# Attention with the keys on the partitions: the maximum subtracted inside the product, no transposes, no loop

**Trace summary.** One profiled execution on the slowest core, in us unless ns is written; L12 is line 12 of the kernel. 1 busy time (PEld: TensorE's weight loads), 2 busy tenths in 40 slices (PEclk: granted clock), 3 DMA queues, 4 the chain that ended last, 5 costly groups with the idle time before them and its releaser, 6 DMA issues. The chain is left out here.

```text
span 2479.4 us, 38165 instructions
## 1 busy us (share of the span) xinstructions
PE 2293.3 (92%) x14261; PEld 2105.2 (85%) x14261; DVE 1598.3 (64%) x2159; ACT 1221.5 (49%) x1956; POOL 1143.1 (46%) x626
## 2 busy tenths in 40 slices
PE   5999999999999999999969998989689995999998
PEld 5999999999999999999957777777578884888887
DVE  5566786767657667776548887888588872113222
ACT  4234653455533564345437887878578762220121
POOL 1455555545345545655437777777400003443420
PEclk9999999999999999999989999999899997999999
DMA  3334444465634444444352322321245525663332
GB/s 129 120 117 150 132 156 150 140 215 180 223 120 137 138 133 148 151 155 159 115 178 86 94 92 82 94 71 33 61 149 165 160 78 186 221 208 99 126 120 85
DMA packets 203457, 331.88 MB, mean 134 GB/s; under 512 B 10288, under 2 KB 96144, under 8 KB 203280
## 3 DMA queue, kind: packets, MB, share of 16 engines
q1 hardware_dynamic: 177712, 275.57, 34.2%
q10 hardware_dynamic: 25568, 54.01, 5.8%
HBM read 223.18 MB, written 106.37 MB: 133 GB/s over the span
## 5 line engine op out<-in xcount | busy, mean ns | idle before, releaser
L623 POOL TENSOR_TENSOR a_w_lo<-a_raw,a_w_hi 128x1024 fp32r<-128x1024 f32 (+1 forms) x152 | 394.3, 2595 | 321.6 <-ACT a_w_hi L960 321.4
L1082 PE MATMUL a_acc<-a_w_hi,a_act_hi 128*128 128x256 f32 (+1 forms) x1512 | 435.1, 288 | 11.2 <-DVE a_stage L794 8.5
L1083 PE MATMUL a_acc<-a_w_lo,a_act_hi 128*128 128x256 f32 (+1 forms) x1512 | 430.6, 285 | 0.0
L1084 PE MATMUL a_acc<-a_w_hi,a_act_lo 128*128 128x256 f32 (+1 forms) x1512 | 430.5, 285 | 0.0
L1082 PE MATMUL a_acc<-a_act_hi,a_w_hi 128*128 128x384 f32 x1120 | 381.7, 341 | 16.4 <-DVE a_stage L794 12.1
L1084 PE MATMUL a_acc<-a_act_hi,a_w_lo 128*128 128x384 f32 x1120 | 376.0, 336 | 0.0
L1083 PE MATMUL a_acc<-a_act_lo,a_w_hi 128*128 128x384 f32 x1120 | 375.8, 336 | 0.0
L1783 POOL TENSOR_TENSOR t_prob<-t_prob,t_rsum 128x1024 f32<-128x1024 f32 (+1 forms) x192 | 308.2, 1609 | 126.0 <-DVE t_rsum L1803 126.0
L960 ACT ACTIVATE a_w_hi<-a_raw 128x1024 fp32r<-128x1024 f32 (+1 forms) x190 | 201.4, 1060 | 330.8 <-PE a_acc L1084 324.0
L1082 PEld LDWEIGHTS a_acc<-a_w_hi,a_act_hi 128*128 128x128 f32 x1512 | 292.3, 193 | 13.1 <-issue 9.6
L1083 PEld LDWEIGHTS a_acc<-a_w_lo,a_act_hi 128*128 128x128 f32 x1512 | 292.2, 193 | 0.0
(11 more groups left out here) (217 smaller groups left out, 5045.5 us busy)
## 6 DMA issues: line engine op xcount, KB each, us to landing
a_raw<-w_in SPq DMA_DIRECT2D x56, 1024.0 KB, 5.3
p_feat<-a_stage ACTq DMA_DIRECT2D x40, 768.0 KB, 4.3
stacks<-a_guest SPq DMA_DIRECT2D x72, 256.0 KB, 2.7
a_raw<-w_in SPq DMA_DIRECT2D x32, 512.0 KB, 4.7
p_tok<-a_stage ACTq DMA_DIRECT2D x20, 768.0 KB, 3.6
t_q<-stacks SPq DMA_DIRECT2D x8, 1536.0 KB, 6.5
t_k<-stacks SPq DMA_DIRECT2D x16, 768.0 KB, 8.9
m_raw<-p_feat SPq DMA_DIRECT2D x24, 512.0 KB, 4.0
```

The lines of the kernel that those rows point to most:

```text
L623: nc.gpsimd.tensor_sub(slot_of(w_lo, r, b), weights_of(r, b), slot_of(w_hi, r, b).bitcast(F32))\
L1082: nc.tensor.matmul(out, s_hi, m_hi, start=begin, stop=False)
L1083: nc.tensor.matmul(out, s_hi, m_lo, start=False, stop=False)
L1084: last = nc.tensor.matmul(out, s_lo, m_hi, start=False, stop=end)
```

**Timings so far.**

| | before |
|---|---|
| time, median of 3 (lowest to highest) | 2480.33 us (2478.17 to 2481.52) |
| span of the profiled execution | 2479.4 us |
| mean granted TensorE clock | 0.975 |
| TensorE, VectorE, ScalarE, GpSimd busy, share of the span | 92%, 64%, 49%, 46% |
| attention: first load issued, first load of the next stage issued | 1263.70 us, 1786.77 us |
| first and last product of the scores start | 1274.2 us, 1765.5 us |
| last product with the values starts | 1776.8 us |
| in 1284 to 1400 us of it: TensorE, VectorE, ScalarE, GpSimd busy | 109.42, 103.60, 93.73, 87.72 us of 116 |

**Task.**

```python
N_HEADS_A, N_KV_A, DH_A = 16, 4, 64
def attend(qb):                                    # a block of queries against all keys
    sc = jnp.einsum('bqkgd,bskd->bkgqs', qb, ka) * scale
    pr = jax.nn.softmax(sc, axis=-1)
    return jnp.einsum('bkgqs,bskd->bqkgd', pr, va)
att = jnp.moveaxis(lax.map(attend, qblocks), 0, 1).reshape(B, S, W_A)
y_a = (att * jax.nn.silu(z_a.astype(f32))).astype(x.dtype) @ w_ao
```

**Patch.**

`attend` is written anew. The work is cut into 160 pairs, each two tiles of 128 keys against 512 queries of one head; a head has 10 pairs in three chunks of 512 queries, chunk 2 (the sample, 2 pairs) first, then chunks 0 and 1 (4 pairs each). The scores are made with the keys on the partitions, so that the probabilities need no transposes. The maximum of a query comes from two products of the high part of the keys ("peak"), six pairs ahead; VectorE reduces it, turns it in blocks of 32, and two small DMAs carry it through memory into row 64 of `q_high`, where a row of ones in `k_low` adds it within the second product of the scores. The sums come from columns of ones beside `v_high`; they go through memory too, are inverted on 128 partitions, go back and are read by 64 partitions, and GpSimd multiplies the result by them. The products with the values are three for each tile of keys in place of two. There is no loop: all 160 pairs stand one after another. All DMAs of the stage are issued by SyncE in the order of the plan. What is left out of the diff: the lines removed (they stand above), and the declaration of semaphores.

```diff
--- before
+++ after
...
+HEADS_SLOT = 2
+NSLOT = HA // HEADS_SLOT
+CHUNKS = (2, 0, 1)
+RINGP, RINGW, NUMS = 4, 4, 3
+BLOCK = 32
+def keys_of(c):
...
+        if c * CH < at + n:
...
+def attention_pairs():
+    pairs = []
+    for hd in range(HA):
+        for k, c in enumerate(CHUNKS):
+            first, tiles = keys_of(c)
+            for i in range(tiles // 2):
+                pairs.append((hd, c, NCH * hd + k, first, i, tiles // 2))
+    return pairs
+NPAIR = len(attention_pairs())
+SLOT_PAIRS = NPAIR // NSLOT
+NCI = HA * NCH
+POOL_PAIRS = tuple(t for t in range(NPAIR) if t % 5 in (1, 3))
+LEAD, VALUE_AT = 6, 2.5
...
+    for t, (hd, c, ci, first, i, count) in enumerate(attention_pairs()):
+        at("pe", t - LEAD + 0.35, "peak", t)
+        at("dve", t - LEAD + 0.8, "maximum", t)
+        at("pe", t, "scores", t)
+        at("act", t + 0.4, "exponent", t)
+        at("act", t + 0.85, "high", t)
+        at("pool" if t in POOL_PAIRS else "dve", t + 1.3, "low", t)
+        at("pe", t + VALUE_AT, "values", t)
+        if i == count - 1:
+            at("dve", t - LEAD + 0.9, "turn maximum", ci)
+            at("sp", t - LEAD + 1.3, "send max", ci)
+            at("sp", t - LEAD + 2.1, "fetch max", ci)
+            done = t + VALUE_AT
+            at("act", done + 0.6, "fold", ci)
+            at("sp", done + 0.9, "send sums", ci)
+            at("sp", done + 1.7, "fetch sums", ci)
+            at("dve", done + 2.5, "invert", ci)
+            at("sp", done + 2.7, "send inverse", ci)
+            at("sp", done + 3.5, "fetch inverse", ci)
+            at("pool", done + 4.4, "normalise", ci)
+            at("pool", done + 4.5, "gate", ci)
+            at("sp", done + 5.5, "store", ci)
+    for s in range(NSLOT):
+        at("sp", (s - 1) * SLOT_PAIRS + 0.5 if s else -2 * LEAD, "load q and k", s)
+        at("sp", (s - 1) * SLOT_PAIRS + VALUE_AT + 5.9 if s else -LEAD, "load v and gate", s)
+    for steps in plan.values():
+        steps.sort(key=lambda step: step[0])
...
+def attend(nc, p_feat, stacks, v_stacks, g_att, peaks, sums):
...
+        pairs = attention_pairs()
...
+        q_full = [sc.sb(f"q_full{s}", [P, 2, T], F32R) for s in range(2)]
+        q_high = [sc.sb(f"q_high{s}", [P, 2, T], F32R) for s in range(2)]
+        k_high = [sc.sb(f"k_high{s}", [P, T], F32R) for s in range(2)]
+        k_low = [sc.sb(f"k_low{s}", [P, T], F32R) for s in range(2)]
+        v_high = [sc.sb(f"v_high{s}", [P, TT, P], F32R) for s in range(2)]
+        v_low = [sc.sb(f"v_low{s}", [P, TT, P], F32R) for s in range(2)]
...
+        prob = [sc.sb(f"prob{r}", [P, 2, CH]) for r in range(RINGP)]
+        p_hi = [sc.sb(f"p_hi{r}", [P, 2, CH], F32R) for r in range(RINGW)]
+        p_lo = [sc.sb(f"p_lo{r}", [P, 2, CH], F32R) for r in range(RINGW)]
+        num = [sc.sb(f"num{b}", [P, CH]) for b in range(NUMS)]
+        spread = [sc.sb(f"spread{b}", [DA, CH]) for b in range(2)]
...
+        tot, inv = (sc.sb(n, [P, 2, CH // P]) for n in ("tot", "inv"))
+        nmax, nmax_t = (sc.sb(n, [P, 2, BLOCK]) for n in ("nmax", "nmax_t"))
+        top = sc.pb("top", [P, 2, CH])
+        scr = [sc.pb(f"scr{b}", [P, 2, CH]) for b in range(2)]
+        out = [sc.pb(f"out{b}", [P, CH]) for b in range(2)]
...
+        last_pair = {ci: t for t, (_, _, ci, _, _, _) in enumerate(pairs)}
+        chunk_of = {ci: (hd, c) for hd, c, ci, _, _, _ in pairs}
+        def await_low(eng, t):
+            if t in POOL_PAIRS:
+                eng.wait_ge(lo_pool, CREDIT + sum(n <= t for n in POOL_PAIRS))
+            else:
+                eng.wait_ge(lo_dve, CREDIT + sum(n not in POOL_PAIRS for n in range(t + 1)))
+        pool_order = [(kind, n) for _, kind, n in plan["pool"]]
+        def pool_steps_before(what, kind, n):
+            return sum(k == what for k, _ in pool_order[:pool_order.index((kind, n))])
+        def chunk_cut(c):
+            return slice(c * CH, (c + 1) * CH)
+        def landed(n):
+            return CREDIT + 16 * (n // 2 + 1)
+        def slot_of_head(hd):
+            return hd // HEADS_SLOT % 2
...
             @block.sync
...
+                for _, kind, n in plan["sp"]:
                     if kind == "load q and k":
...
+                        b, hd, kv = n % 2, HEADS_SLOT * n, HEADS_SLOT * n // GRP
+                        if n >= 2:
+                            sp.wait_ge(scored, CREDIT + SLOT_PAIRS * (n - 1))
+                        sp.dma_start(k_high[b][:].bitcast(F32), stacks[HA + kv]).then_inc(head_loaded[b], 16)
+                        sp.dma_start(q_full[b][:, 0, :].bitcast(F32), stacks[hd]).then_inc(head_loaded[b], 16)
+                        sp.dma_start(k_low[b][0:DA, :].bitcast(F32), stacks[HA + KVA + kv, 0:DA, :]).then_inc(low_loaded[b], 16)
+                        sp.dma_start(q_high[b][0:DA, :, :].bitcast(F32),
+                                     stacks[hd:hd + 2, 0:DA, :].rearrange("n p t -> p n t")).then_inc(low_loaded[b], 16)
+                        sp.dma_start(q_full[b][:, 1, :].bitcast(F32), stacks[hd + 1]).then_inc(rest_loaded[b], 16)
                     elif kind == "load v and gate":
...
+                        b, kv = n % 2, HEADS_SLOT * n // GRP
+                        if n >= 2:
+                            sp.wait_ge(gated, CREDIT + NCI // NSLOT * (n - 1))
+                        for dst, cut in ((v_high, slice(0, DA)), (v_low, slice(DA, P))):
+                            sp.dma_start(dst[b][:, :, 0:DA].bitcast(F32), v_stacks[:, kv, cut].rearrange("(t p) d -> p t d", p=P))\
+                                .then_inc(v_loaded[b], 16)
+                        row = R_ZA + HEADS_SLOT * DA * n
+                        sp.dma_start(gate[b][:], p_feat[row:row + HEADS_SLOT * DA, :].rearrange("(n p) t -> p n t", p=DA))\
+                            .then_inc(v_loaded[b], 16)
+                    elif kind == "send max":
+                        sp.wait_ge(max_turned, CREDIT + n + 1)
+                        sp.dma_start(peaks[n], nmax_t[:, n % 2, :]).then_inc(max_sent[n % 2], 16)
+                    elif kind == "fetch max":
+                        hd, c = chunk_of[n]
+                        sp.wait_ge(max_sent[n % 2], landed(n))
+                        if n == 0:
+                            sp.wait_ge(q_edged, CREDIT + 2)
+                        row = q_high[slot_of_head(hd)][DA:DA + 1, hd % 2, chunk_cut(c)].bitcast(F32)
+                        sp.dma_start(row.rearrange("o (j b c) -> o j b c", j=CH // P, c=BLOCK),
+                                     peaks[n:n + 1].rearrange("n (b r) c -> n r b c", r=BLOCK)[:, 0:CH // P])\
+                            .then_inc(max_loaded[n % 2], 16)
+                    elif kind == "send sums":
+                        sp.wait_ge(folded, CREDIT + n + 1)
+                        sp.dma_start(sums[0, n:n + 1, :], num[n % NUMS][DA:DA + 1, :]).then_inc(sums_sent[n % 2], 16)
+                    elif kind == "fetch sums":
+                        sp.wait_ge(sums_sent[n % 2], landed(n))
+                        sp.dma_start(tot[:, n % 2, :], sums[0, n].rearrange("(p j) -> p j", p=P)).then_inc(sums_loaded[n % 2], 16)
+                    elif kind == "send inverse":
+                        sp.wait_ge(inv_made, CREDIT + n + 1)
+                        sp.dma_start(sums[1, n].rearrange("(p j) -> p j", p=P), inv[:, n % 2, :]).then_inc(inv_sent[n % 2], 16)
+                    elif kind == "fetch inverse":
+                        sp.wait_ge(inv_sent[n % 2], landed(n))
+                        if n >= 2:
+                            sp.wait_ge(normed, CREDIT + n - 1)
+                        sp.dma_start(spread[n % 2][:], sums[1, n:n + 1, :].to_broadcast([DA, CH])).then_inc(inv_loaded[n % 2], 16)
                     elif kind == "store":
...
+                        hd, c = chunk_of[n]
+                        sp.wait_ge(gated, CREDIT + n + 1)
+                        sp.dma_start(g_att[hd * DA:(hd + 1) * DA, chunk_cut(c)], att[n % 2][:]).then_inc(stored[n % 2], 16)
...
+                    sp.wait_ge(stored[b], CREDIT + 16 * NCI // 2)
             @block.gpsimd
...
+                for b in range(2):
+                    nc.gpsimd.memset(q_high[b][DA:P, :, :].bitcast(F32), 0.0).then_inc(q_edged, 1)
+                pool.wait_ge(q_edged, CREDIT + 2)
+                for b in range(2):
+                    nc.gpsimd.memset(v_low[b][:, :, DA:P].bitcast(F32), 0.0).then_inc(v_edged, 1)
+                pool.wait_ge(v_edged, CREDIT + 4)
+                for _, kind, n in plan["pool"]:
+                    if kind == "low":
+                        pool.wait_ge(gated, CREDIT + pool_steps_before("gate", kind, n))
+                        pool.wait_ge(hi_made, CREDIT + n + 1)
+                        nc.gpsimd.tensor_sub(p_lo[n % RINGW][:], prob[n % RINGP][:], p_hi[n % RINGW][:].bitcast(F32))\
+                            .then_inc(lo_pool, 1)
+                    elif kind == "normalise":
```

(174 more changed lines are left out.)

67 lines of the change are left out of this document (removed).

**After the run.** Run time went up by 5.7%.

The kernel became slower: 2621.02 us (2617.48 to 2623.4, four executions) against 2479.25 us for the kernel before beside it, a ratio of 1.0567 with a 95% interval of 1.0552 to 1.0582. The profiled execution spans 2621.6 us at a mean granted TensorE clock of 0.949.

A forecast was written before the change was run, and what follows sets the result against it. TensorE was taken to set the attention's pace, with small transfers stalling behind loads. 2480 - 43 (less waiting) + 63 (query and key loads) + 14 (value loads) = 2514 us; predicted 2512 us, range 2440 to 2585 us.

The forecast's parts named there:

- the price of the stalls: In the attention: 9 us at each of seven loads, 63 us, and 2 us at each load of values, 14 us.
- TensorE sets the pace, at 12 products of 0.23 us for each pair: In the attention: TensorE bounds before and after, other engines fit beneath a pair's 2.76 us; 1920 products take 442 us.
- Without stalls the stage would be 43 us shorter: Attention stage: less waiting between engines and at the loop's ends; it ends near 1744 us against 1787.
- Each load of queries and keys stalls the scores for 9 us, 63 us in all: At seven slot loads of 3.5 MB, some 12 us, issued just before chunk 0's maxima, wanted about 3 us later.
- A load of values costs 2 us, 14 us in all: In the attention: small transfers wait behind each load of values, 2 us of stall each, 14 us in all.
- Small transfers wait because they share a queue with the loads: Maxima and sums use the loads' queue: 0.2 KB took 5.0 us to land, against 2.2 us for a free store.
- the way to the other side: In the attention: small transfers slip past the loads, nothing stalls, kernel takes 2440 us; chance of faster 0.33.

**Why the direction was right and the size was not.**

The forecast was slower, at 2512 us with 2440 to 2585 as its range; the kernel took 2621 us against 2479, so the direction held and the range did not. **The main cause of the slowdown is that each slot's loads (the operands of two heads) go out in bursts that keep the 16 DMA engines full for up to 18 us, and that the maxima and sums, which the new attention sends through memory in small transfers, are held until such a burst is nearly over.** With the same loads issued one by one, 2 to 4 pairs apart, the kernel took 2508.5 us: 112.5 of the 142 us go with the bursts. That edit also moved most loads right behind a fetch of the maxima, and how much that order gives alone was not measured.

The step of the forecast that failed is the price of the stalls: 63 us at the loads of queries and keys and 14 at those of values, 77 in all, measured 107.2 and 46.7, and nothing for the clock and the other pairs. Step by step:

- *TensorE sets the pace, at 12 products of 0.23 us for each pair.* Right where nothing stalls: pairs then start 2.72 us apart (forecast 2.76). The other engines have the time, but not always in time: with the loads one by one TensorE still waits 20.0 us for GpSimd's low parts and 11.9 for VectorE's maxima.
- *Without stalls the stage would be 43 us shorter.* Nearly right as a count: 159 distances of 2.72 us are 58.8 us less than the 491.3 us that the scores took before; the head (up to the first scores) is 14.2 us longer, since the first six peaks take from 1271.5 to 1285.5 us, in turn with VectorE and at the slow clock, and the first maxima come 3.5 us later still; the tail is 9.0 us longer, for the sums' way through memory. That leaves 36 us of gain. No run reached it: even the last 20 pairs, with no load under way, lose 6.2 us.
- *Each load of queries and keys stalls the scores for 9 us, 63 us in all.* The mechanism was right, the term was too small: 107.2 us. The burst of 3.5 MB was put at 12 us; the DMA engines were full or nearly so for 18 (1446 to 1464), and the fetch issued at 1449.25 held the scores until 1464.15. The seven waits on the maxima at these loads are 8.0 to 15.1 us, 89.5 in sum.
- *A load of values costs 2 us, 14 us in all.* The step furthest off by proportion: 46.7 us. Sums go through memory too, VectorE takes its steps in order, and at the reciprocal it stands for them (5.3 us at the load of 1485 us); the maximum of the peaks comes behind that, and TensorE waits for it 3.7 to 4.7 us, 30.4 us in seven.
- *Nothing was set down for the clock.* After a stall TensorE was granted half of its clock, 1.2 GHz, and products started 0.43 us apart for the next 3 to 6 us. The two terms above exceed their waits by 34 us (107.2 + 46.7 - 89.5 - 30.4), and some 28 of these are this: 144 products started at half clock behind the 14 stalls, 0.2 us dearer each. The Trainium skill describes such waits for DMA that let the clock fall, so that the next stretch starts slow, in "TensorE: Matmul & The Clock Gate", section "HAM oscillation — how this bites in real kernels"; the trace agrees, with 0.43 us after the wait and 0.23 before.
- *Nothing was set down for the other pairs.* They lose 21.9 us.
- Sum: -36 + 107 + 47 + 22 = 140, the stage's measured difference. The forecast had -43 + 63 + 14 = 34.
- *Small transfers wait because they share a queue with the loads.* Wrong as to what is shared. With the loads moved to ScalarE's queue the kernel still took 2589.9 us; a 16 KB store in the other queue took 9.3 us to land during the burst, against a median of 2.0 in that run. The DMA engines themselves are full. What the move gave back, 31 us, is all that can be put to the queue, net of ScalarE's time for issuing. The row that the forecast leaned on, a 0.2 KB store that took 5.0 us, is the median of four; two of these (4.5 and 6.9 us) were issued at 729.97 and 730.32 us, when the last load of their queue had landed (729.49).
- *If small transfers slipped past the loads, the kernel would take 2440 us.* This was the way to the other side, and nothing measured comes near it: with the loads one by one it is 2508.5 us.
- Fetching the maxima earlier is no way out: made ten pairs ahead in place of six, they no longer stalled the scores, but the kernel took 2628.7 us in its one execution, since the inverse sums stand behind the same burst and GpSimd held the products with the values for 103.3 us.

What stays open: with the loads spread, the kernel is still 1.1% slower than before. Its trace puts 20.0 us to late maxima, 20.0 to GpSimd's low parts and 11.9 to VectorE, beside the longer head and tail. Most of this is not the loads: its last 20 pairs, with no load under way and the DMA engines 13% busy, lose 7.0 us, about as much as the slots before (4.8 to 10.8). So the small transfers and the order of steps cost TensorE time by themselves. No run has the whole new attention without loads; with the loads only cut to 16 partitions (2540.5 us) the bursts were not wholly gone.

**What to carry to other kernels.**

A small transfer that an engine waits for should be priced at the time of the largest burst that can be under way when it is issued: here 14.9 us behind a burst in its own queue, and 9.3 and 6.3 us for a store and the fetch behind it during a burst in the other. If its slack is smaller, issue the loads one by one between such transfers. Replacing on-chip work (transposes, a bias, a row sum) by a trip through memory makes an engine that takes its steps in order stand still for each trip that comes late, and some came late here with no load under way. And a long stall costs more than its length, because the products behind it start at the slow clock: about 2 us more for each of the 14 stalls here.

**What the runs showed of the hardware that was not expected.**

- Loads to 64 partitions were slower than loads of the same size to 128. With the loads issued one by one, `q_high` (64 partitions) landed after a median of 6.0 us and `q_full` (128 partitions) after 4.6, 768 KB both; the gate, also 768 KB to 64 partitions, took 6.5:

```profile
t_q_full<-stacks SPq DMA_DIRECT2D x16, 768.0 KB, 4.6
...
t_q_high<-stacks SPq DMA_DIRECT2D x8, 768.0 KB, 6.0
```

- The DMA engines can be busy while the rate falls: in the burst the rate was 260 GB/s at first and then 145 to 204 GB/s, at a busy share of 0.81 to 1.03.
- VectorE's subtraction of two tiles of 128 x 1024 took 1.2 us alone, but 1.56 us in the mean of 96 in the kernel after; one that ran beside GpSimd's subtraction took 3.08 us (1468.40 us). No stall of TensorE followed that one.
